# Norms per tile of 128 tokens, the last combine of a layer in six PSUM banks, and projection that starts per tile, in a two-layer hybrid attention and mixture-of-experts step

**Profiler page.** How to read it: one execution, slowest core, us unless ns; L and a number is a source line. 1 busy time by engine, 2 the same in 40 slices (tenths; PEclk the granted TensorE clock), 3 DMA queues, 4 the chain that set the end, 5 groups by cost and what they waited for, 6 DMA issues and landing times.

```text
span 1983.1 us, 19079 instructions
## 1 busy us (share of the span) xinstructions
PE 1803.9 (91%) x7788; PEld 872.6 (44%) x7788; DVE 546.0 (28%) x1137; ACT 321.1 (16%) x788; POOL 135.3 (7%) x226
## 2 busy tenths in 40 slices
PE   6999999999998988888789999999998989898876
PEld 2555555654532322322245655566554333332221
DVE  1233225333421212221122342333334222121213
ACT  2232222220310000100022322222112001010001
POOL 2221030000000000000032400300000000000000
PEclk8999999999999999999989999999998999999999
DMA  9236222143799999999951472313428999999996
GB/s 353 95 149 256 99 94 75 64 191 127 311 424 423 424 423 423 423 424 423 423 178 70 154 273 85 117 43 127 170 107 324 424 423 423 423 423 424 423 423 272
DMA packets 79174, 541.97 MB, mean 273 GB/s; under 512 B 10088, under 2 KB 10328, under 8 KB 17648
## 3 DMA queue, kind: packets, MB, share of 16 engines
q1 hardware_dynamic: 75088, 529.98, 65.4%
q0 software_dynamic: 4000, 10.77, 1.8%
HBM read 537.50 MB, written 3.21 MB: 273 GB/s over the span
## 4 chain that ended last, share of the span: by engine, by line
PE 61%; SPq 29%; DMA 4%; DVE 3%; issue 2%; ACT 2%; DVEq 0%
SPq L515 29%; PE banks L1487 13%; PE banks L1471 12%; PE banks L1849 11%; PE banks L1508 6%; PE banks L1760 4%; PE banks L1370 4%; DMA arena<-in_w_exp 3%; PE banks L1655 1%; PE banks L1914 1%; PE banks L1602 1%; PE banks L1713 1%; PE banks L1426 1%; DMA ring<-in_w_att 1%; PE banks L1826 1%
## 5 line engine op out<-in xcount | busy, mean ns | idle before, releaser
L1849 PE MATMUL banks<-arena 128*64 128x512 f32 x1536 | 355.2, 597 | 38.2 <-DMA arena<-in_w_exp 24.3
L1849 PE MATMUL banks<-ring,arena 128*64 128x512 f32 x1536 | 354.1, 596 | 29.8 <-DMA ring<-in_w_exp 21.7
L1487 PE MATMUL banks<-arena,ring 128*128 128x384 f32 x768 | 252.7, 487 | 0.0
L1471 PE MATMUL banks<-ring,arena 128*128 128x384 f32 (+1 forms) x768 | 243.7, 479 | 2.0 <-ACT arena L708 2.0
L1849 PEld LDWEIGHTS banks<-arena 128*64 128x64 f32 x1536 | 103.8, 136 | 266.3 <-issue 175.6
L1849 PEld LDWEIGHTS banks<-ring,arena 128*64 128x64 f32 x1536 | 104.7, 137 | 258.2 <-issue 179.6
L1487 PEld LDWEIGHTS banks<-arena,ring 128*128 128x128 f32 x768 | 145.1, 190 | 98.9 <-issue 1.5
L1471 PEld LDWEIGHTS banks<-ring,arena 128*128 128x128 f32 x768 | 145.9, 191 | 96.3 <-issue 3.0
L1317 DVE TENSOR_TENSOR arena<-banks,arena 32x512 f32<-32x512 f32 (+1 forms) x128 | 87.9, 687 | 276.7 <-PE banks L1849 275.4
L1370 PE MATMUL banks<-arena 128*128 128x128 f32 (+3 forms) x740 | 109.4, 283 | 54.6 <-DVE arena L1304 18.5
L1370 PEld LDWEIGHTS banks<-arena 128*128 128x128 f32 (+3 forms) x740 | 84.6, 142 | 119.1 <-issue 47.0
(11 more groups left out here) (209 smaller groups left out, 1233.6 us busy)
## 6 DMA issues: line engine op xcount, KB each, us to landing
ring<-in_w_exp SPq DMA_DIRECT2D x192, 1024.0 KB, 26.5
arena<-in_w_exp SPq DMA_DIRECT2D x192, 1024.0 KB, 26.6
ring<-in_w_att SPq DMA_DIRECT2D x83, 1024.0 KB, 7.0
ring<-in_w_att SPq DMA_DIRECT2D x26, 768.0 KB, 8.4
arena<-in_w_att SPq DMA_DIRECT2D x9, 1024.0 KB, 8.8
ring<-in_w_att SPq DMA_DIRECT2D x8, 672.0 KB, 20.2
arena<-gate_rows POOLq DMA_DIRECT2D x4, 1024.0 KB, 7.5
arena<-in_x_sample SPq DMA_DIRECT2D x1, 1024.0 KB, 8.5
```

The lines of the kernel that those rows point to most:

```text
L1471: ins = pe.matmul(ps[:, 0:width], hT[:, k, P * t:P * t + P], slots[n][:, c0:c0 + width], start=k == 0, stop=k == KC - 1)
L1487: ins = pe.matmul(ps[:, 0:TOK], w[:, k, P * (c % 2):P * (c % 2) + P], hT[:, k], start=k == 0, stop=k == KC - 1)
L1849: ins = pe.matmul(PS[64 * h:64 * h + 64, bank], lhs(k), slots[i][:, c0:c0 + BF], start=k == 0, stop=k == KC - 1)
```

**Starting point.**

- median of 3 runs: 1985.12 us (1984.61 to 1988.52)
- the profiled execution's own time: 1984.92 us
- its span: 1983.1 us, 19079 instructions
- PE busy: 1803.9 us (91%)
- VectorE busy: 546.0 us (28%)
- ScalarE busy: 321.1 us (16%)
- HBM read: 537.50 MB, 273 GB/s over the span

**Computes.**

```python
def rmsnorm(x, g):
    y = x * lax.rsqrt(jnp.mean(x * x, axis=-1, keepdims=True) + EPS)
    return y * g

def trunk_layer(x, cond, p, lam_init, pos, ctx):
    mod = (jax.nn.silu(cond) @ p['w_ada'] + p['b_ada']).reshape(-1, 1, 6 * D_MODEL)
    shift1, scale1, gate1, shift2, scale2, gate2 = jnp.split(mod, 6, axis=-1)
    h = rmsnorm(x, p['norm1']) * (1.0 + scale1) + shift1
    y, own = attention_branches(h, p, lam_init, pos, ctx)   # z = h @ p['w_in'], three mixers, gates, w_out
    x = x + gate1 * y
    h = rmsnorm(x, p['norm2']) * (1.0 + scale2) + shift2
    x = x + gate2 * expert_choice_ffn(h, p)                 # 16 experts, top 48 tokens each, SwiGLU
    return x, own

# after the last layer
y_prompt = rmsnorm(xp, final_norm)
y_sample = rmsnorm(xs, final_norm)
```

**Patch.** Each norm becomes a chain per tile: Square, mean, root, reciprocal and scaling of one tile carry their own signals. The final norm uses the same functions. The turns of one tile fill two banks of their own (six in all), so that no turn waits for an eviction; ScalarE evicts the first four chunks of each tile and VectorE the last four, as 4 x 128 columns each. In layer 0 the turns of all tiles are issued inside `ada(0, 0)` after its sixth block (k == 5); the turn of the condition moves from bank 0 to bank 6, and the turn of the stacked vectors moves behind `ada(0, 0)`. In layer 1 two tiles are turned before the projection and the third after the projection of the first. The projection of a tile waits only for that tile's evictions. The last combine of a layer uses six banks, so that its products wait for none of its additions, and VectorE scales tile 0 between the fifth and the sixth addition.

```diff
             def norm_root(l):
                 for t in range(NT):
                     if l:
                         act.wait_ge(comb_ok.s, comb_ok.at(l, 2 * t - 4))
-                    ins = nc.scalar.activation(XN[:, t], X[:, t], ACT.Square, accum_out=ST[:, t:t + 1])
-                ins.then_inc(ss_ok.s, 1)
-                act.wait_ge(ms_ok.s, ms_ok.at(l, 1))
-                nc.scalar.activation(RS, RS, ACT.Sqrt).then_inc(root_ok.s, 1)
+                    nc.scalar.activation(XN[:, t], X[:, t], ACT.Square, accum_out=ST[:, t:t + 1]).then_inc(ss_ok.s, 1)
+                    act.wait_ge(ms_ok.s, ms_ok.at(l, t + 1))
+                    nc.scalar.activation(RS[:, t:t + 1], RS[:, t:t + 1], ACT.Sqrt).then_inc(root_ok.s, 1)
...
-            def ht_even(l):
-                for c in range(0, KC, 2):
-                    act.wait_ge(ht_mm.s, ht_mm.at(l, c + 1))
-                    ps = PS[:, 4 + c % 4]
-                    for s, lo, hi in ((0, 0, P), (1, P, TOK)):
-                        ins = nc.scalar.activation(hT[:, c, lo:hi], ps[:, lo:hi], ACT.Identity,
-                                                   scale=AA[:, 0, s, c:c + 1], bias=MODC[:, s, c:c + 1])
+            def ht_first_half(l):
+                for t in range(NT):
+                    act.wait_ge(ht_mm.s, ht_mm.at(l, t + 1))
+                    for c in range(4):
+                        ins = nc.scalar.activation(hT[:, c, P * t:P * t + P], PS[:, 2 * t, P * c:P * c + P], ACT.Identity,
+                                                   scale=AA[:, 0, min(t, 1), c:c + 1], bias=MODC[:, min(t, 1), c:c + 1])
                     ins.then_inc(ht_act.s, 1)
...
-            def norm_rows(l):
-                dve.wait_ge(ss_ok.s, ss_ok.at(l, 1))
-                nc.vector.tensor_scalar(RS, ST, 1.0 / D, EPS, ALU.mult, ALU.add).then_inc(ms_ok.s, 1)
-                dve.wait_ge(root_ok.s, root_ok.at(l, 1))
-                link(nc.vector.reciprocal(RS, RS), l)
-                for t in range(NT):
-                    nc.vector.tensor_scalar(XN[:, t], X[:, t], RS[:, t:t + 1], None, ALU.mult).then_inc(xn_ok.s, 1)
+            def norm_mean(l, t):
+                dve.wait_ge(ss_ok.s, ss_ok.at(l, t + 1))
+                nc.vector.tensor_scalar(RS[:, t:t + 1], ST[:, t:t + 1], 1.0 / D, EPS, ALU.mult, ALU.add)\
+                    .then_inc(ms_ok.s, 1)
+            def norm_rows(l, t):
+                dve.wait_ge(root_ok.s, root_ok.at(l, t + 1))
+                nc.vector.reciprocal(RS[:, t:t + 1], RS[:, t:t + 1]).then_inc(rec_ok.s, 1)
+                dve.wait_ge(rec_ok.s, rec_ok.at(l, t + 1))
+                if l < DEPTH:
+                    ins = nc.vector.tensor_scalar(XN[:, t], X[:, t], RS[:, t:t + 1], None, ALU.mult)
+                else:
+                    ins = nc.vector.scalar_tensor_tensor(out=XN[:, t], in0=X[:, t], scalar=RS[:, t:t + 1], in1=FNG,
+                                                         op0=ALU.mult, op1=ALU.mult)
+                ins.then_inc(xn_ok.s, 1)
...
+                if l + 1 == DEPTH:
+                    dve.wait_ge(fn_in.s, 16)
+                for n in range(4):
+                    add(n)
+                norm_mean(l + 1, 0)
+                add(4)
+                norm_rows(l + 1, 0)
+                add(5)
+                for t in range(1, NT):
+                    norm_mean(l + 1, t)
+                    norm_rows(l + 1, t)
...
-            def norm_turn(l):
-                pe.wait_ge(xn_ok.s, xn_ok.at(l, NT))
+            def norm_turn(l, t):
+                pe.wait_ge(xn_ok.s, xn_ok.at(l, t + 1))
                 for c in range(KC):
-                    if c >= 4:
-                        freed = ht_dve if c % 2 else ht_act
-                        pe.wait_ge(freed.s, freed.at(l, (c - 4) // 2 + 1))
-                    for t in range(NT):
-                        ins = turn(PS[:, 4 + c % 4, P * t:P * t + P], XN[:, t, P * c:P * c + P])
-                        if (c, t) == (0, 0):
-                            settle(ins)
-                    ins.then_inc(ht_mm.s, 1)
+                    ins = turn(PS[:, 2 * t + c // 4, P * (c % 4):P * (c % 4) + P], XN[:, t, P * c:P * c + P])
+                    if c == 0:
+                        settle(ins)
+                ins.then_inc(ht_mm.s, 1)
...
                 for k in range(KC):
                     ins = ada_block(l, i, k, ps)
+                    if i == 0 and k == 5:
+                        for t in range(NT):
+                            norm_turn(0, t)
...
                 if l == 0:
-                    ada(0, 0, PS[:, 0]).then_inc(ada_mm.s, 1)
+                    ada(0, 0, PS[:, 6]).then_inc(ada_mm.s, 1)
+                    pe.wait_ge(vec_in.s, DEPTH * 48)
+                    turn(PS[:, 7, 0:P], NR).then_inc(vec_t.s, 1)
                     pe.wait_ge(vec_ok.s, 2)
                     pe.wait_ge(mod_row.s, mod_row.at(0, 1))
-                    mod_turn(ROW0, PS[:, 3]).then_inc(mod_t.s, 1)
-                norm_turn(l)
-                pe.wait_ge(ht_act.s, ht_act.at(l, 4))
-                pe.wait_ge(ht_dve.s, ht_dve.at(l, 4))
+                    mod_turn(ROW0, PS[:, 7]).then_inc(mod_t.s, 1)
+                else:
+                    norm_turn(l, 0)
+                    norm_turn(l, 1)
                 units = [("c0", u) for u in range(4)]
                 for t in range(NT):
+                    if l and t == 1:
+                        norm_turn(l, 2)
+                    pe.wait_ge(ht_act.s, ht_act.at(l, t + 1))
+                    pe.wait_ge(ht_dve.s, ht_dve.at(l, t + 1))
                     for h in range(2):
                         project(l, ("c0", t, h), units, ZA_W, 336, 336 * h, t, (t, h) == (2, 1))
...
-                        pe.wait_ge(comb_ok.s, comb_ok.in_group(l, g, max(n - 1, 0)))
+                        pe.wait_ge(comb_ok.s, comb_ok.in_group(l, g, max(n - 1, 0) if g + 1 < NG else 0))
...
-                            ins = pe.matmul(PS[:, 6 + h, c:c1], w, YS[0 if t else 1][:, BF * h + c:BF * h + c1],
+                            ins = pe.matmul(combine_bank(g, n)[:, c:c1], w, YS[0 if t else 1][:, BF * h + c:BF * h + c1],
```

More of the change, by code:

```diff
@@ L274, in packed_experts @@
     return np.ascontiguousarray(out).reshape(DEPTH, NE, EXP_UNITS * P, SLOT)
-DVE_LINKS = 108
+DVE_LINKS = 107
 POOL_LINKS = 24
@@ L419, in backbone @@
         gain_mm, gain_row = sem("gain_mm", 1), sem("gain_row", 1)
-        ss_ok, root_ok, ms_ok, xn_ok = sem("ss_ok", 1), sem("root_ok", 1), sem("ms_ok", 1), sem("xn_ok", NT)
+        ss_ok, root_ok, ms_ok, xn_ok = sem("ss_ok", NT), sem("root_ok", NT), sem("ms_ok", NT), sem("xn_ok", NT)
         ss_t, root_t, ms_t, xn_t = sem("ss_t", NT), sem("root_t", NT), sem("ms_t", NT), sem("xn_t", NT)
         h2_mm, h2_act, h2_dve = sem("h2_mm", NT), sem("h2_act", NT), sem("h2_dve", NT)
-        ht_mm, ht_act, ht_dve = sem("ht_mm", 8), sem("ht_act", 4), sem("ht_dve", 4)
+        ht_mm, ht_act, ht_dve = sem("ht_mm", NT), sem("ht_act", NT), sem("ht_dve", NT)
         user_mm = sem("user_mm", len(USERS))
@@ L455, in backbone, with combine_bank @@
         fn_in, y_out = sem("fn_in"), sem("y_out")
-        fin_ss, fin_ms, fin_root, fin_rec, fin_ok = (sem("fin_ss"), sem("fin_ms"), sem("fin_root"), sem("fin_rec"),
-                                                     sem("fin_ok"))
+        rec_ok = sem("rec_ok", NT)
         def gather_bank(g, c):
             return PS[:, (4, 5, 6, 7, 1, 3, 4, 5)[c] if g == 0 else 6 + c % 2]
+        def combine_bank(g, n):
+            return PS[:, 6 + n % 2 if g + 1 < NG else n]
         def h2_pieces(n):
@@ L521, in _ @@
               .then_inc(fn_in.s, 16)
-            sp.wait_ge(fin_ok.s, 1)
+            sp.wait_ge(xn_ok.s, xn_ok.at(DEPTH, 1))
             sp.dma_start(a["y_prompt"].rearrange("b p d -> (b p) d"), XN[:, 0]).then_inc(y_out.s, 16)
             for t in range(1, NT):
-                sp.wait_ge(fin_ok.s, t + 1)
+                sp.wait_ge(xn_ok.s, xn_ok.at(DEPTH, t + 1))
                 sp.dma_start(a["y_sample"].rearrange("b (t p) d -> t p (b d)", p=P)[t - 1], XN[:, t])\
@@ L691, in norm_root @@
                         act.wait_ge(comb_ok.s, comb_ok.at(l, 2 * t - 4))
-                    ins = nc.scalar.activation(XN[:, t], X[:, t], ACT.Square, accum_out=ST[:, t:t + 1])
-                ins.then_inc(ss_ok.s, 1)
-                act.wait_ge(ms_ok.s, ms_ok.at(l, 1))
-                nc.scalar.activation(RS, RS, ACT.Sqrt).then_inc(root_ok.s, 1)
+                    nc.scalar.activation(XN[:, t], X[:, t], ACT.Square, accum_out=ST[:, t:t + 1]).then_inc(ss_ok.s, 1)
+                    act.wait_ge(ms_ok.s, ms_ok.at(l, t + 1))
+                    nc.scalar.activation(RS[:, t:t + 1], RS[:, t:t + 1], ACT.Sqrt).then_inc(root_ok.s, 1)
             def rows_out_first(l):
                 act.wait_ge(ada_mm.s, ada_mm.at(l, 1))
-                nc.scalar.copy(ROW0, PS[:, 0] if l == 0 else PS[:, 2]).then_inc(mod_row.s, 1)
-            def ht_even(l):
-                for c in range(0, KC, 2):
```

(67 more changed lines are left out.)

**Outcome.** About level: a run takes 0.47% less time than it did.

The changed kernel takes 1977.32 us (median; 1975.33 to 1978.60) beside 1986.29 us for the kernel before, a ratio of 0.9953 with a 95% interval of 0.9941 to 0.9965: 9 us faster. The profiled execution took 1977.32 us, and its span is 1975.5 us.

The account below looks back on a forecast made before the run. The change acts at three seams where TensorE waits for the norm chain; between them PE or the weight stream sets the pace. 2.7 + 0.8 - 0.3 = 3.2 us, to 1981.9 us, range 1979.0 to 1985.5.

Parts of the forecast that it names:

- The step that charged 1.5 us for a lower clock in layer 1: Layer 1's head: PE having idled most of six microseconds, the projection owes perhaps 1.5 us at the lower clock.
- the sum for this head, 2.7 us: Layer 1's head, from layer 0's last combine into the projection: the prediction counted a net gain of 2.7 us.
- Its own terms (5 earlier, less 0.9 and 1.5): Layer 1's head: projection starts 5 us earlier, owing 0.9 us for the third tile's turns and perhaps 1.5 for lower clock.
- The step that called layer 0's head even, and took 0.3 us off: Layer 0's head: last block about 1.8 us later, 1.8 us given back behind it, 0.3 us possibly lost in the projection.
- The cost of a projection that starts at the lower clock, put at 0.3 us: Layer 0's head: a projection that starts at the lower clock may cost 0.3 us.
- The block time of 1.80 us that the prediction read for the sixth block: Layer 0's weight-paced blocks: PE still at the lower clock at the sixth, 1.80 us a block, so 24 turns take about 3.7.
- The end was sized at 0.8 us: Kernel's end: scaling of tile 0 fills VectorE's 1.09 us wait; with unchained products and new round trips, 0.8 us gained.
- The step that put all between the three places at nothing: Between the two layer heads and the end, PE or the weight stream sets the pace; no gain was counted there.

**Why the prediction was wrong.**

**The main cause that the runs show is layer 1's head: from layer 0's last combine to the copy of layer 1's sixth projection it took 41.47 us instead of 44.16, at the full clock in the combine of both.** That is 2.7 us, from a projection that starts 5.9 us earlier, behind a norm chain per tile and turns at the full clock, less what it then waits. The other two places give less: 1.2 us in layer 0's head (first projection copied at 39.45 us instead of 40.63) and 1.3 us from the last combine to the end (13.9 us instead of 15.2, at the full clock). Together they are 5.2 us. The whole change gained 9.0 us (1977.32 us against 1986.29, ratio 0.9953), and 7.8 us when timed a second time (1978.36 against 1986.13, ratio 0.9959), so 2.6 to 3.8 us came from elsewhere.

The times of the parts are too wide to rank them. The kernel before with layer 0's head alone changed gained 3.0 us (1983.13 against 1986.13; 1.2 to 4.8 by the interval). The whole change with layer 0's head undone gained 3.4 us (1982.75 against 1986.16; 0.4 to 4.8 by the interval), although its first head was 1.4 us longer than the one of before. No run changed layer 1's head alone, and none undid it as a whole.

**The clock in layer 1's head.** The old head ends its combine, leaves TensorE idle for over 4 us while one chain serves three tiles, and then turns at the lower clock: 24 turns took 5.38, 5.15 and 5.10 us in the three traces with the old head, at a granted clock of 0.50 to 0.56 while they ran, with full clock in the combine of two of them. In the changed kernel TensorE is idle for 0.79 us before each of the first two sets of eight turns, the clock is 1.00, and eight turns take 1.09 us. None of the five traces with the new head has the low clock in these turns. At that rate 24 turns take 3.3 us, so about 2 us of the earlier start are an estimate of what the clock gave; no run parts it from the earlier chain. The Trainium skill, on the page "TensorE: Matmul & The Clock Gate" (Part 1), states that the clock gate has two states, 1.2 and 2.4 GHz, and that activity releases the lower one. The granted clocks of 0.50 and 1.00 in these turns agree with it.

**The step that charged 1.5 us for a lower clock in layer 1 failed.** The prediction expected the projection there to begin at the lower clock, since TensorE would have idled most of six microseconds. It ran at 1.00. The projection also starts 5.9 us earlier than at an equal clock before (10.8 instead of 16.8 us after the combine's start), not 5.

**It missed a wait that the change itself makes.** ScalarE copies the projections of tile 0 only after it has evicted tile 2, which is turned after those very projections; TensorE waits 2.12 us for the bank. The two copies start at 1019.62 us, behind the evictions of 1018.24, though the first product was long done. The Trainium skill's page "TensorE: Matmul & The Clock Gate" (under "Architectural detail") states that ScalarE and VectorE take their instructions strictly in order, and these rows agree with it. That the sum for this head, 2.7 us, came out as measured was luck. Its own terms (5 earlier, less 0.9 and 1.5) give 2.6. The runs have 5.9 earlier, less 1.0 for the third tile's turns and 2.1 for the wait that was not seen, which leaves 2.8, beside 2.7 measured from end to end. With the third tile turned ahead and the projection waiting for all tiles, the stretch took 40.8 instead of 41.5 us: of the change's parts here, the projection per tile gained nothing.

**The step that called layer 0's head even, and took 0.3 us off, failed.** It put the last weight-paced block 1.8 us later and gave exactly that back. Measured between the first traces, the block ended 0.9 us later (30.97 against 30.08), because the 24 turns took 2.84 us instead of 3.7 and the last two blocks followed back to back. Behind it the path shrank by 2.1 us (3.66 instead of 5.75 to the projection). That is 1.2 us gained. The size hangs on the clock. In four of the five traces with this head the turns took 2.84 us; in the fifth, at a mean clock of 0.71, they took 3.92, near the forecast. In two of the five a low stretch, some microseconds at a granted clock of 0.50, fell into the projection, and the first copy came at 41.15 and 42.14 us, later than before. The cost of a projection that starts at the lower clock, put at 0.3 us, was 1.7 in the first of these. The block time of 1.80 us that the prediction read for the sixth block is the seventh's; the sixth took 1.93, at the lower clock too, so nothing hangs on it.

**The end was sized at 0.8 us and gave 1.3 only at the full clock.** This was seen in one trace, that of the change with layer 0's head undone. In both traces of the changed kernel the last combine fell into a low stretch (8.46 and 8.45 us instead of 5.39), and so it did with all tiles turned ahead of layer 1's projection (8.43 us); from there to the end these took 17.0 us, 1.8 more than the 15.2 of the three traces with the old end, none of which had the low clock there. Whether the new order makes this stretch likelier is open.

**The step that put all between the three places at nothing failed, and it took the gain out of the range.** The prediction let PE or the weight stream set the pace there. The 5.2 us of the three places alone, taken from its 1985.12, would have given 1979.9 us, inside the range. The first traces of the two kernels are 7.6 us apart, and the landmarks part them: 1.2 us up to the first copy, 1.6 from there to layer 0's last combine (with the low stretch at 99.7 us, which the second trace of the kernel before does not have), 4.4 in layer 1's head (1.7 of it gone when the old combine ran at the full clock), 2.1 from the sixth copy to the last combine, and 1.8 lost at the end. The stretch from layer 1's sixth copy to the last combine took 921.5 to 922.0 us in the three traces with the old layer 1's head and 919.84 and 919.85 in the two traces of the changed kernel, though the change leaves its instructions alone. It took 920.7 to 922.0 us in the traces of the change with one part undone. Some 1.0 us of this goes with the clock near 1500 us. The mean granted clock from 1490 to 1520 us was 0.83 in the changed kernel and with layer 0's head undone, and 0.77 in the five other traces, and the way from the sixth copy to the next combine took 574.4 us in the former and 575.4 to 576.0 in the latter. Why the low stretch is shorter there is open, and so is the surplus of layer 0's head, alone on the kernel before, over its 1.2 us.

The mean granted clocks point the same way. Over 51 executions of the kernel before it was 0.9846, and over ten with layer 0's head undone and the rest changed 0.9872. Read as time at the half clock, the difference is an estimate of 10 us less; the low stretch around the turns in layer 1's head is 6.8 of them. The rest would be worth up to 2 us.

The range of 6.5 us stood around the path alone, and its low end of 1979.0 lay 1.7 us above the median. The forecast also started from 1985.12 us, where the kernel before measured 1986.29 beside the changed one, so the gain was missed by more than the time: 3.2 us forecast, 9.0 measured.

**What to carry to other kernels.**

When a norm sits between two stretches of matmuls, chain it per tile so that the first tile's scaling stands ahead of the last additions: here the matmuls behind it started 5.9 us earlier, some 2 us of it, by the estimate above, because the turns ran at the full clock. When consumers start per tile, check the program order of the engine that evicts: a later tile's eviction ahead of an earlier tile's copy cost 2.1 us and ate the gain. Work put between weight-paced blocks can cost less than it takes: 2.84 us of turns made the last block end 0.9 us later.

**What the runs showed of the hardware that was not expected.**

The same program has low stretches of TensorE's clock at different places: the changed kernel's first projection took 6.5 us to its copy in one execution and 4.8 in another, from the same start within 0.01 us, with granted clocks of 0.50 and 1.00. There a stretch of 3.4 us cost 1.7 us. The Trainium skill's page "TensorE: Matmul & The Clock Gate", Part 1, also states that the same kernel measures different numbers of slow matmuls from run to run, because the gate's timing is free-running. A difference between two single traces is therefore not a difference between two kernels: 1.7 of the 4.4 us by which the first two traces put layer 1's head ahead was such a stretch in the combine.

The clock column is not to be trusted before the record of it begins. In the opening of two traces (the changed kernel's second one, and that of layer 0's head alone) blocks of eight matmuls take 1.94 us while the windows give 1.00; in the changed kernel's first trace such a block takes 1.94 us at 0.50. The mean clocks of kernels with a different opening are not compared here for that reason.
